# Hybrid encoder layer on eight cores: small loads behind x^T, four key tiles together, a query tile moved ahead of the other half's sums, channel matrices formed among the f tiles

## The chip, the cores and the metric

The kernel runs on the 8 cores of one Trainium2 chip. Two cores share one of the 4 batch rows: each computes the output for 1024 of the 2048 positions and keeps the keys, values and Fourier inputs of all 2048. Nothing is exchanged between cores. The metric is the device time in microseconds (us) of the slowest core; smaller is better.

## The reference

One layer of a bidirectional encoder, batch 4, 2048 positions, 2048 channels:

```
u = rmsnorm(x);  [q | k | v | f] = u @ W_in            # 1024 | 256 | 256 | 1024 channels
q, k = axial_rope(rmsnorm_per_head(q)), axial_rope(rmsnorm_per_head(k))
a_out = rmsnorm(softmax(q k^T / sqrt(128)) v)          # 8 query heads, 2 key heads
f_out = rmsnorm(Re(fft2(f over positions, channels of a group)) @ w_fmix)   # 8 groups of 128
h = x + concat(a_out, f_out) @ W_out
up = conv3(rmsnorm(h) @ W_up);  h = h + (silu(gate) * val) @ W_down
y = rmsnorm(h)
```

## The kernel before

The program is one list of operations, written in program order and given to five engines: PE (TensorE), ACT (ScalarE), DVE (VectorE), POOL (GpSimd) and SP (SyncE, whose queue issues DMAs; POOL issues the weight loads, which cast to bf16). Each engine runs its own operations in exactly the order of the list. A recording layer adds the semaphore waits from the keys that each operation reads and writes. All matmuls are recorded by the helper at line 213 (`mm`), transposes at 217, ACT operations at 229, DVE operations at 235 to 257, DMAs at 260. The order of everything is therefore the order of the code, and an operation that waits holds up all that stands behind it on its engine.

**P1, own half of x.** x^T arrives in 16 tiles of 128 channels x 1026 positions through 4 staging buffers (`x_load`, on SP, apart from two on ACT). `x_conv` squares a tile on ACT and scales and casts it on DVE into `uO`. For each of the 16 tiles PE runs seven 512-column matmuls (positions 0 to 895 against the f weights, block 3 of W_in in pieces tagged `wk`) and `x_stat`, nine one-column matmuls that sum the squares. Tile k + 4 is loaded after tile k is converted. Among the steps stand: at k = 7 the loads of `ident` (the identity matrix for transposes) and of the gains `gq_bc` and `gk_bc` (each broadcast to 128 partitions); at k = 13 `rope_fill(4)`, which loads the first four rotary tables and multiplies them by the gain on POOL; at k = 14 the five pieces of the k/v weights (`wv`). After the loop `x_r1` turns the sums into the 1/rms per position, and block 0 of W_in (first half of q) is loaded.

**P2, projections.** The last own f tile; then the k/v projection of own position tiles 0 to 4 together (for each of 16 channel tiles five matmuls, into PSUM banks 2 to 6), `kv_post` of tiles 0 to 3, tile 5 alone into bank 2, `kv_post` of 4 and 5, tiles 6 and 7. `kv_post` copies V, normalises the key tile (`qk_post`: squares, Ln and Exp on ACT, five DVE operations with the rotary table) and leaves the transposes on PE to a list `pend`; `flush(2)` runs the oldest of these. `rope_fill(3)` loads the next table into the buffer that came free. Then nine query tiles of the first half of the heads with `oth_step` between them (load and conversion of the other half of x, `uR`), eight f tiles of the second 512 channels with the rest of `oth_step`, the remaining `x_stat` of the other half and its `x_r1`; then alternately a query tile (`q_tile`, second half of the heads) and a key tile of the other half. Then `fold_pair`: eight times two f tiles of the other half (32 matmuls), which DVE folds with the own half by eight operations into `f_lo` and `f_hi`.

**P3, attention.** 128 steps p; a head has 8 of them. Step p: `s_pair(p)` (two 512-column matmuls and one Exp of 1024 columns on ACT), one item of the list `fill` in some steps, `pv_pair(p - 2)` (eight matmuls of 129 columns; with the last pair of a head four DVE operations). `fill` holds four `ab_unit` (the 128 x 128 channel matrices `AB` of two groups each: four 128-column matmuls and two DVE operations), 32 `z_unit` (the DFT over positions: four matmuls of 257 columns and a DVE cast), and five steps for the two halo positions: `halo_s` (32 matmuls of 8 columns and an Exp), `halo_pv` (32 of 129 columns), `halo_tr`, `halo_f` (32 of one column) and `halo_ss` (a DVE square, one matmul, two DVE operations). Items are taken in steps 0 and 1, then where p mod 8 is 1, 2, 4 or 6 up to step 71, from 72 on where it is 1, 2 or 5. Step 69 contains `attn_fin`: a DVE sum, Ln and Exp on ACT, four DVE scalings of 1024 columns. At step 72 four `atail` (eight transposes and one DVE operation each) are put into `fill` at every other place. From step 100 on `out_mm` and its followers stand in steps of their own. The projections and the FFN behind (P4 to P7) are not touched.

Of the kernel before, what the change touches and what calls it, by code (L numbers as in the profile page):

```python
# [138 lines left out]
def build_program():  # L139
# [33 lines left out]
    with es:  # L173
# [363 lines left out]
        for k in range(16):  # L537
# [3 lines left out]
            if k == 7:  # L541
                dma("sp", ident, ident_d, [], [("ident", 0)], "c_ident")
                dma("sp", gq_bc, gq_d.partition_broadcast(128), [], [("gq_bc", 0)], "c_gq")
                dma("sp", gk_bc, gk_d.partition_broadcast(128), [], [("gk_bc", 0)], "c_gk")
            if k in paced:
                load_win_pieces(3, [2], "wk", [[("uO", k)]], i=s3, p0=3 + (k + 1) // 2, k0=5 + k)
            if k == 13:
                rope_fill(4)
# [39 lines left out]
        for k in range(16):  # L588
            for t in range(5):
                mm(ps(2 + t), uO[:, k, t * 128:(t + 1) * 128], w2[:, k, :], k == 0, k == 15,  # L590
                   [("uO", k), ("wv", k), ("slot", s2)], [("ps", 2 + t)])
# [3 lines left out]
        psacc_ctr[0] = 0  # L595
        bank = proj(own_lhs(5 * 128), 128, uOk, s2)
        flush(2)
        kv_post(4, 6)
        kv_post(5, bank)
        for t in range(6, 8):  # L600
# [21 lines left out]
        while done[1] < 16:  # L622
            x_stat(False, done[1], None)
            done[1] += 1
        x_r1(False)
        assert (s2, s1, s4) == (1, 2, 0)
        for t in range(8):
            q_tile(t, 1, s1)
            kv_tile(8 + t, s2)
# [46 lines left out]

        fold = {}
        for t in range(4):
            fold_pair(t, 1, s4)
        for t in range(4):  # L680
            fold_pair(t, 0, s3b)

# [33 lines left out]

        def ab_unit(i):
            def go():
                b = z_bank()
                for g in (2 * i, 2 * i + 1):  # L720
                    for a in range(2):
                        c = (2 * (g % 2) + a) * 128
                        mm(ps(b)[:, c:c + 128], ccs[:, a, :], wfb[:, g * 128:(g + 1) * 128], True, True,
                           [("ccs", 0), ("wfb", 0)], [("ps", b)])
                pv = ps(b).rearrange("p (g a d) -> p g a d", g=2, a=2)
                ks = [("AB", 2 * i), ("AB", 2 * i + 1)]
                copy_any(1, AB[:, 2 * i:2 * i + 2, 0:2, :], pv, [("ps", b)], ks)
                tsc(AB[:, 2 * i:2 * i + 2, 2, :], pv[:, :, 1, :], -1.0, None, ALU.mult, None, [("ps", b)], [("ABm", i)])
            return go
# [97 lines left out]
        fill = collections.deque([ab_unit(i) for i in range(4)])  # L827
        for g in range(8):
# [749 lines left out]
```

How the kernel before makes its waits and increments, by code:

```python
        def emit(engname, eng):  # L1400
            seen = {}
            for o_ in S_.per[engname]:
                for d in o_.deps:
                    if d.stream:
                        k = ("d", d.stream)
                        val = d.sval
                        sem = stream_sems[d.stream]
                    else:
                        g = (d.sigval - 1) // SEM_GEN
                        k = ("e", d.eng, g)
                        val = d.sigval - g * SEM_GEN
                        sem = eng_sems[d.eng][g]
                        if seen.get(("e", d.eng, g + 1), 0) > 0:
                            continue
                    if seen.get(k, 0) >= val:
                        continue
                    seen[k] = val
                    eng.wait_ge(sem, val)
                if o_.fn is None:
                    continue
                ins = o_.fn(eng)
                if o_.stream:
                    ins.then_inc(stream_sems[o_.stream], 16)
                elif o_.signal:
                    g = (o_.sigval - 1) // SEM_GEN
                    ins.then_inc(eng_sems[o_.eng][g], 1)
```

## Time and profile before

| what | us |
|---|---|
| runs of the kernel before, median of three | 1540.74 |
| fastest of these | 1540.3 |
| the profiled execution, its own time | 1540.67 |
| its span on the slowest core (core 5), first to last instruction | 1539.1 |
| spans of the eight cores | 1532.3 to 1539.1 |
| PE busy | 1460.5 |

How to read it: the profile is of one execution on the slowest core. Busy time is counted per engine; PE is busy in 95% of the span, so what can be won is mostly in its idle stretches and in stretches where its granted clock is low. The clock column gives the granted clock as a share of full speed: 1.00 is 2.4 GHz and 0.50 is 1.2 GHz. In square brackets behind a row stands the idle time of the engine ahead of it and what ended it. The chain of waits follows the last instruction back to what released each step.

### The profile page before, as it was taken

What the parts mean: (1) busy time and instruction counts of PE and PEld (TensorE: products, weight loads), DVE (VectorE), ACT (ScalarE), POOL (GpSimd) and SP (SyncE); (2) the same over time, 40 slices, a digit from 0 to 9 for tenths busy, and PEclk for the clock granted to TensorE, in tenths of its full rate; (3) what the DMA queues carried; (4) which work ended last, traced back from release to release, by engine and by line L of the source; (5) the groups of instructions that cost most, each with busy time, mean ns of one, the idle gap of its engine ahead of it and who ended that gap; (6) DMA issues with size and microseconds to landing.
All of it is one profiled execution on the core that took longest, in us unless ns stands there. A gap on an engine that the chain in (4) does not pass through costs nothing.

```text
span 1539.1 us, 25354 instructions; the slowest of 8 cores (1532.3 to 1539.1 us)
## 1 busy us (share of the span) xinstructions
PE 1460.5 (95%) x10115; PEld 884.7 (57%) x10115; DVE 707.4 (46%) x979; ACT 455.5 (30%) x795; POOL 69.7 (5%) x97
## 2 busy tenths in 40 slices
PE   5789899899879998999999999999999999999996
PEld 2344444567658665666654466664456665446655
DVE  2166377634455548444442244443234444223477
ACT  3256351377763222222210022220012222002244
POOL 1112110000000000000000000000000000000000
PEclk9899999999989999999999999999999999999999
DMA  9886314301407622253234442524444424255205
GB/s 217 155 192 170 79 32 91 56 1 38 102 1 189 114 56 55 56 101 65 55 69 82 93 86 55 97 42 82 75 90 77 89 42 83 53 100 108 56 13 207
DMA packets 44117, 131.74 MB, mean 86 GB/s; under 512 B 3809, under 2 KB 15074, under 8 KB 43874
## 3 DMA queue, kind: packets, MB, share of 16 engines
q0 software_dynamic: 23856, 90.44, 32.1%
q1 hardware_dynamic: 19858, 38.63, 7.8%
q10 hardware_dynamic: 288, 1.05, 0.4%
q8 instruction: 82, 1.34, 0.3%
q14 instruction: 33, 0.27, 0.1%
HBM read 212.16 MB, written 8.39 MB: 143 GB/s over the span
## 4 chain that ended last, share of the span: by engine, by line
PE 88%; DMA 4%; DVE 4%; issue 2%; ACT 1%; SPq 0%; DVEq 0%; ACTq 0%; POOL 0%; POOLq 0%
PE psum L213 87%; DMA arena<-xT_own 2%; DVE arena L235 2%; ACT arena L229 1%; DVE arena L241 1%; DMA arena<-xT_oth 1%; PE psum L217 1%; DMA arena<-rope 1%; DVE arena L907 0%; DVE arena L239 0%; DVE arena L257 0%; SPq L260 0%; DVE arena L252 0%; DVEq L1418 0%; DVEq L173 0%
## 5 line engine op out<-in xcount | busy, mean ns | idle before, releaser
L213 PE MATMUL psum<-arena 128*128 128x344 bf16 (+8 forms) x9881 | 1451.7, 307 | 67.2 <-ACT arena L229 19.9
L213 PEld LDWEIGHTS psum<-arena 128*128 128x128 bf16 x9881 | 869.3, 98 | 631.5 <-issue 97.0
L241 DVE SCALAR_TENSOR_TENSOR arena<-psum,arena 128x1026 f32<-128x1026 f32 (+1 forms) x208 | 248.8, 1203 | 352.1 <-ACT arena L229 331.8
L229 ACT ACTIVATE arena<-psum,arena 128x1026 f32<-128x1026 f32 (+6 forms) x127 | 130.0, 1026 | 761.0 <-PE psum L213 760.3
L235 DVE TENSOR_TENSOR arena<-psum,arena 128x512 f32<-128x512 f32 (+8 forms) x250 | 163.4, 658 | 284.9 <-PE psum L213 222.2
L229 ACT ACTIVATE arena<-arena 128x4 f32<-128x4 f32 (+11 forms) x284 | 156.8, 566 | 203.9 <-DVE arena L235 137.5
L229 ACT ACTIVATE arena<-psum 128x1024 bf16<-128x1024 f32 (+5 forms) x271 | 170.6, 665 | 108.7 <-PE psum L213 71.0
L235 DVE TENSOR_TENSOR arena<-arena 128x256 f32<-128x256 f32 (+10 forms) x265 | 168.7, 666 | 41.4 <-ACT arena L229 17.3
L245 DVE TENSOR_SCALAR arena<-arena 128x1024 bf16<-128x1024 f32 (+5 forms) x49 | 33.5, 705 | 69.1 <-DMA arena<-xT_own 38.6
L241 DVE SCALAR_TENSOR_TENSOR arena<-arena 128x342 bf16<-128x342 f32 (+4 forms) x100 | 55.5, 602 | 4.7 <-ACT arena L229 3.0
L260 POOL DMA_DIRECT2D arena<-wup x22 | 16.4, 743 | 561.3 <-PE psum L213 540.6
L257 DVE CAST arena<-psum 128x257 bf16<-128x257 f32 (+2 forms) x37 | 17.2, 466 | 48.1 <-PE psum L213 47.5
L427 POOL TENSOR_TENSOR arena<-arena 128x256 f32<-128x256 f32 x34 | 28.1, 833 | 148.5 <-DMA arena<-rope 148.5
L260 POOL DMA_DIRECT2D arena<-wdn x14 | 10.6, 756 | 363.9 <-PE psum L213 363.9
L217 PEld LDWEIGHTS psum<-arena 128*128 128x128 bf16 (+2 forms) x234 | 17.2, 103 | 13.8 <-issue 6.6
L217 PE MATMUL psum<-arena 128*128 128x128 bf16 (+2 forms) x234 | 21.7, 227 | 2.5 <-DVE arena L235 2.5
L229 ACT ACTIVATION_READ_ACCUMULATOR arena<-psum 128x1 f32 (+1 forms) x108 | 22.9, 212 | 0.0
L260 POOL DMA_DIRECT2D arena<-wout x4 | 3.0, 742 | 250.4 <-PE psum L213 143.7
L260 POOL DMA_DIRECT2D arena<-win x18 | 11.1, 625 | 44.0 <-DVE arena L245 29.4
L249 DVE TENSOR_REDUCE arena<-arena 128x4 f32<-128x512 bf16 (+1 forms) x18 | 11.4, 632 | 1.7
L252 DVE RECIPROCAL arena<-psum 128x4 f32<-128x4 f32 (+1 forms) x17 | 3.1, 179 | 10.0 <-PE psum L213 10.0
L907 DVE COPY arena<-psum 128x1024 f32<-128x1024 f32 x4 | 4.9, 1225 | 6.0 <-PE psum L213 6.0
(22 smaller groups left out, 16.5 us busy)
## 6 DMA issues: line engine op xcount, KB each, us to landing
arena<-wup POOLq DMA_DIRECT2D x22, 2048.0 KB, 14.3
arena<-wdn POOLq DMA_DIRECT2D x12, 1536.0 KB, 10.6
arena<-xT_nat SPq DMA_DIRECT2D x16, 513.0 KB, 12.6
arena<-win POOLq DMA_DIRECT2D x4, 2048.0 KB, 26.3
arena<-xT_oth SPq DMA_DIRECT2D x16, 512.0 KB, 5.4
arena<-wout POOLq DMA_DIRECT2D x4, 2048.0 KB, 21.2
arena<-xT_own SPq DMA_DIRECT2D x14, 513.0 KB, 11.4
y<-arena SPq DMA_DIRECT2D x12, 384.0 KB, 3.0
```

Of the source, the lines that this page charges most:

```text
L213: return S_.op("pe", lambda e: e.matmul(out, lhsT, rhs, start=start, stop=stop, skip_group_check=skip), reads, writes)
L217: return S_.op("pe", lambda e: e.transpose(out, in_, idn), reads, writes)
L229: return S_.op("act", lambda e: e.activation(out, in_, func, **kw), reads, writes)
L235: return dve(lambda e: e.tensor_tensor(out, in0, in1, op), reads, writes)
L241: return dve(lambda e: e.scalar_tensor_tensor(out, in0, scalar, in1, op0, op1), reads, writes)
L245: return dve(lambda e: e.tensor_scalar(out, in0, s1, s2, op0), reads, writes)
L249: return dve(lambda e: e.tensor_reduce(out, in_, AX.X, ALU.add), reads, writes)
L252: return dve(lambda e: e.reciprocal(out, in_), reads, writes)
L257: return dve(lambda e: e.tensor_copy(out, in_), reads, writes)
L260: return S_.op(eng, lambda e: e.dma_start(out=out, in_=in_, **kw), reads, writes, stream=stream)
L427: S_.op("pool", lambda e, i=i, gb=gb: e.tensor_tensor(ropet[i], ropet[i], gb, ALU.mult), [("ropet", i), gk_], [("ropet", i)])
L907: dve(lambda e, src=pout: e.tensor_copy(fcp, src), pk, [("fcp", 0)])
```

## The change

Four edits, all of them in the order of the program; no buffer changes its place.

1. **Small loads.** `ident`, `gq_bc`, `gk_bc` and the first four rotary tables are recorded at k = 15 of P1, behind the last x^T load, in the order `gk_bc`, four tables, `ident`, `gq_bc`. With them the four POOL products of the tables stand behind the five `wv` pieces, no longer ahead of them.
2. **Four key tiles together.** Own tiles 0 to 3 (banks 2 to 5) together, then `kv_post` of these, then tiles 4 to 7 one by one, starting with bank 6.
3. **Query tile ahead.** The first `q_tile` of the second half of the heads stands ahead of the last `x_stat` of the other half and its `x_r1`.
4. **Channel matrices.** `ab_unit` leaves `fill`: unit t stands behind `fold_pair(t, 0)`, in PSUM bank 7, and ACT makes both copies (the negated one by its scale). `fill` starts with the z units of groups 4 to 7, then 0 to 3, so all that stands in it comes four items earlier.

```diff
-            if k == 7:
+            if k == 15:
+                dma("sp", gk_bc, gk_d.partition_broadcast(128), [], [("gk_bc", 0)], "c_gk")
+                rope_fill(4)
                 dma("sp", ident, ident_d, [], [("ident", 0)], "c_ident")
                 dma("sp", gq_bc, gq_d.partition_broadcast(128), [], [("gq_bc", 0)], "c_gq")
-                dma("sp", gk_bc, gk_d.partition_broadcast(128), [], [("gk_bc", 0)], "c_gk")
             if k in paced:
                 load_win_pieces(3, [2], "wk", [[("uO", k)]], i=s3, p0=3 + (k + 1) // 2, k0=5 + k)
-            if k == 13:
-                rope_fill(4)
...
         for k in range(16):
-            for t in range(5):
+            for t in range(4):
...
         for t in range(4):
             kv_post(t, 2 + t)
-        psacc_ctr[0] = 0
-        bank = proj(own_lhs(5 * 128), 128, uOk, s2)
-        flush(2)
-        kv_post(4, 6)
-        kv_post(5, bank)
-        for t in range(6, 8):
+        psacc_ctr[0] = 4
+        for t in range(4, 8):
             kv_tile(t, s2)
...
-        while done[1] < 16:
-            x_stat(False, done[1], None)
-            done[1] += 1
-        x_r1(False)
         for t in range(8):
             q_tile(t, 1, s1)
+            if t == 0:
+                while done[1] < 16:
+                    x_stat(False, done[1], None)
+                    done[1] += 1
+                x_r1(False)
             kv_tile(8 + t, s2)
...
+        def ab_unit(i):
+            for g in (2 * i, 2 * i + 1):
+                for a in range(2):
+                    c = (2 * (g % 2) + a) * 128
+                    mm(ps(7)[:, c:c + 128], ccs[:, a, :], wfb[:, g * 128:(g + 1) * 128], True, True,
+                       [("ccs", 0), ("wfb", 0)], [("ps", 7)])
+            pv = ps(7).rearrange("p (g a d) -> p g a d", g=2, a=2)
+            ks = [("AB", 2 * i), ("AB", 2 * i + 1)]
+            act(AB[:, 2 * i:2 * i + 2, 0:2, :], pv, AF.Copy, [("ps", 7)], ks)
+            act(AB[:, 2 * i:2 * i + 2, 2, :], pv[:, :, 1, :], AF.Copy, [("ps", 7)], [("ABm", i)], scale=-1.0)
...
         for t in range(4):
             fold_pair(t, 0, s3b)
+            ab_unit(t)
...
-        def ab_unit(i):
-            def go():
-                b = z_bank()
...
-                copy_any(1, AB[:, 2 * i:2 * i + 2, 0:2, :], pv, [("ps", b)], ks)
-                tsc(AB[:, 2 * i:2 * i + 2, 2, :], pv[:, :, 1, :], -1.0, None, ALU.mult, None, [("ps", b)], [("ABm", i)])
-            return go
...
-        fill = collections.deque([ab_unit(i) for i in range(4)])
-        for g in range(8):
+        fill = collections.deque()
+        for g in (4, 5, 6, 7, 0, 1, 2, 3):
```

The queue of SP in P1, before (`xT_own` are the tiles of x^T, `gq` and `gk` the gains):

```order
L260 DMA arena<-g1T 128x16
L260 DMA arena<-xT_own 128x1026 x10
L260 DMA arena<-ident 128x128
L260 DMA arena<-gq 128x256
L260 DMA arena<-gk 128x256
L260 DMA arena<-xT_own 128x1026 x4
L260 DMA arena<-rope 128x256 x11
```

and now:

```order
L260 DMA arena<-g1T 128x16
L260 DMA arena<-xT_own 128x1026 x14
L260 DMA arena<-gk 128x256
L260 DMA arena<-rope 128x256 x4
L260 DMA arena<-ident 128x128
L260 DMA arena<-gq 128x256
L260 DMA arena<-rope 128x256 x7
```

The last four tiles of x^T no longer stand behind three small loads. On POOL, at the same place, the four products of the tables (L427) and the weight pieces (`win`; the two pieces of 1024 and the three of 2048 columns are `wv`, 4x2048 is a whole block), as the difference prints them:

```order
 L260 DMA arena<-win 128x512 x2
-L260 DMA arena<-win 128x1024 x7
+L260 DMA arena<-win 128x1024 x9
+L260 DMA arena<-win 128x2048 x3
 L427 TENSOR_TENSOR arena<-arena 128x256 x4
-L260 DMA arena<-win 128x1024 x2
-L260 DMA arena<-win 128x2048 x3
 L260 DMA arena<-win 128x4x2048 x2
```

The `wv` pieces now come ahead of the products. The third place is PE between the last f tile of the second 512 channels and the first key tile of the other half (512-column matmuls are projections, 16 to a tile; the one-column ones are `x_stat`, eight to a tile of x), as the difference prints it:

```order
 L213 MATMUL psum<-arena 128x1 x8
 L213 MATMUL psum<-arena 128x512 x16
-L213 MATMUL psum<-arena 128x1 x24
-L213 MATMUL psum<-arena 128x512 x64
+L213 MATMUL psum<-arena 128x1 x8
+L213 MATMUL psum<-arena 128x512 x16
+L213 MATMUL psum<-arena 128x1 x16
+L213 MATMUL psum<-arena 128x512 x48
```

A query tile of 16 matmuls now stands ahead of the last 16 sums. The fourth place is DVE around `attn_fin` in attention, before (the 128x4 sum and the four 128x1024 scalings are `attn_fin`'s; then comes `halo_pv` with its 8x2 reciprocal; the 128x32 product, much further down, is the square of `halo_ss`):

```order
L249 TENSOR_REDUCE arena<-arena 128x4
L245 TENSOR_SCALAR arena<-arena 128x1024 x4
L252 RECIPROCAL arena<-psum 8x2
L235 TENSOR_TENSOR arena<-psum,arena 8x256
L252 RECIPROCAL arena<-psum 128x4
...
L257 COPY arena<-psum 128x16
L235 TENSOR_TENSOR arena<-psum,arena 128x8x128
L235 TENSOR_TENSOR arena<-arena 128x32
```

and now:

```order
L257 CAST arena<-psum 128x16
L257 COPY arena<-psum 128x16
L249 TENSOR_REDUCE arena<-arena 128x4
L245 TENSOR_SCALAR arena<-arena 128x1024 x4
L235 TENSOR_TENSOR arena<-arena 128x32
L249 TENSOR_REDUCE arena<-psum 128x4
```

and PE in steps 69 to 71 now (the 128x32 matmul is that of `halo_ss` in step 70, which reads the square; 128x512 x2 is `s_pair`, 128x129 x8 is `pv_pair`):

```order
L213 MATMUL psum<-arena 128x512 x2
L213 MATMUL psum<-arena 128x129 x8
L213 MATMUL psum<-arena 128x512 x2
L213 MATMUL psum<-arena 128x32
L213 MATMUL psum<-arena 128x129 x8
L213 MATMUL psum<-arena 128x512 x2
```

The square of `halo_ss` has moved to directly behind the four scalings on DVE, and the matmul that reads it stands one step behind the one that contains `attn_fin`; all five halo steps now lie ahead of step 72, and the four `atail` follow in steps 73, 74, 77 and 81.

## Rows read from the trace of the kernel before

**Rows 1.** The page: its span.
```profile
span 1539.1 us, 25354 instructions; the slowest of 8 cores (1532.3 to 1539.1 us)
```

**Rows 2.** Timeline of SP, then DMA issues with us to landing, P1.
```profile
31.59 0.73 SPq L260 DMA_DIRECT2D arena<-gk  x1
32.53 8.16 SPq L260 DMA_DIRECT2D arena<-xT_own  x4
...
arena<-gk SPq DMA_DIRECT2D x1, 128.0 KB, 10.6
```

**Rows 3.** Windows of P1: length, PE, PEld, DVE, ACT, POOL busy, clock, DMA share, GB/s.
```profile
38.90:42.20 3.30, 1.95 (x19) 1.00 (x16) 0.76 (x1) 1.06 (x1) 0.00 (x0) 1.00 0.68 124
42.20:46.40 4.20, 0.00 (x0) 0.00 (x0) 0.00 (x0) 0.00 (x0) 0.00 (x0) 0.88 0.98 237
```

**Rows 4.** Timeline of PE, end of P1: start, us, operation, idle before and releaser.
```profile
39.85 1.88 PE L213 MATMUL psum<-arena 128*128 128x512 bf16 x16 [0.88 <-DVE arena L245]
47.51 9.32 PE L213 MATMUL psum<-arena 128*128 128x512 bf16 x64 [5.78 <-DVE arena L245]
```

**Rows 5.** Timeline of POOL, end of P1 (table products, weight loads).
```profile
52.05 2.93 POOL L427 TENSOR_TENSOR arena<-arena 128x256 f32<-128x256 f32 x4 [15.82 <-DMA arena<-rope]
54.94 3.46 POOL L260 DMA_DIRECT2D arena<-win  x6
```

**Rows 6.** Timeline of PE, own key tiles.
```profile
83.58 3.61 PE L213 MATMUL psum<-arena 128*128 128x512 bf16 x16 [2.10 <-DVE arena L235]
...
96.59 0.37 PE L217 MATMUL psum<-arena 128*128 128x128 bf16 x2 [2.04 <-DVE arena L235]
96.76 5.22 PE L213 MATMUL psum<-arena 128*128 128x512 bf16 x16
```

**Rows 7.** The chain of waits, own key tiles: start, us, what.
```profile
84.40 9.54 DMA arena<-rope
...
102.08 3.45 PE psum L213 x16
```

**Rows 8.** Timeline of PE around the other half's last sums.
```profile
165.74 0.35 PE L213 MATMUL psum<-arena 128*128 128x1 bf16 x8 [3.15 <-ACT arena L229]
167.65 16.05 PE L213 MATMUL psum<-arena 128*128 128x1 bf16 x72 [1.55 <-ACT arena L229]
```

**Rows 9.** Timelines of PE, then DVE, at the start of attention.
```profile
289.26 0.59 PE L213 MATMUL psum<-arena 128*128 128x512 bf16 x2 [0.94 <-ACT arena L229]
...
288.63 2.50 DVE L235 TENSOR_TENSOR arena<-arena 128x512 bf16<-128x512 f32 x4
291.05 0.69 DVE L257 CAST arena<-psum 128x512 bf16<-128x512 f32 x1
291.65 0.42 DVE L245 TENSOR_SCALAR arena<-psum 128x256 bf16<-128x256 f32 x1
300.02 0.45 DVE L257 CAST arena<-psum 128x257 bf16<-128x257 f32 x1 [2.23 <-PE psum L213]
```

**Rows 10.** Windows of the first two heads (columns as in rows 3).
```profile
292.21:302.06 9.85, 9.85 (x81) 7.11 (x81) 3.19 (x7) 5.12 (x6) 0.00 (x0) 0.71 1.04 180
311.91:321.76 9.85, 9.50 (x99) 6.70 (x98) 3.96 (x8) 7.85 (x9) 0.00 (x0) 1.00 0.01 2
```

**Rows 11.** Timelines of DVE, ACT and PE around `attn_fin` (step 69).
```profile
379.54 2.74 DVE L245 TENSOR_SCALAR arena<-arena 128x1024 bf16<-128x1024 f32 x4 [2.02 <-ACT arena L229]
...
377.93 1.02 ACT L229 ACTIVATE arena<-psum 128x1024 bf16<-128x1024 f32 x1 [0.28 <-PE psum L213]
378.85 0.59 ACT L229 ACTIVATE arena<-arena 128x4 f32<-128x4 f32 x2
...
374.52 10.66 PE L213 MATMUL psum<-arena 128*128 128x129 bf16 x148 [0.35 <-DVE arena L235]
```

**Rows 12.** Timeline of DVE: the reciprocals that end two heads in a row.
```profile
403.41 0.18 DVE L252 RECIPROCAL arena<-psum 128x4 f32<-128x4 f32 x1
411.88 0.18 DVE L252 RECIPROCAL arena<-psum 128x4 f32<-128x4 f32 x1 [4.77 <-PE psum L213]
```

More of the change, by code:

```diff
@@ L715, in own_map @@
             return [(0, 128, 1024 - col0, -1)]
-        def ab_unit(i):
-            def go():
-                b = z_bank()
[L720 to L726, printed above, removed]
-                copy_any(1, AB[:, 2 * i:2 * i + 2, 0:2, :], pv, [("ps", b)], ks)
-                tsc(AB[:, 2 * i:2 * i + 2, 2, :], pv[:, :, 1, :], -1.0, None, ALU.mult, None, [("ps", b)], [("ABm", i)])
-            return go
         def fold_at(par, a, t, g):
```

## The prediction, made before the changed kernel was timed

> **What bounds the kernel now.** I read the page first: a span of 1539.1 us [rows 1], with PE busy for most of it, so a change of order can win only where PE waits or runs at the low clock. Its own time was 1540.67 us, 1.6 us around the span, 0.07 us from the median of 1540.74; the sum below is made against 1540.67. Then I read the chain of waits and the timeline of PE for the first 470 us, since nothing behind attention moves. Five places touch this change: 5.78 us of PE idle in P1 for x^T tile 12 [rows 4], 2.10 and 2.04 us among the key tiles [rows 6], 3.15 and 1.55 us at the other half's last sums [rows 8], 0.94 and 2.36 us at the start of attention [rows 9], and step 69 of attention, where PE does not wait at all today [rows 11]. Last the windows, for the clock.
>
> **Small loads.** Tile 12 was issued at 32.53 behind `gk`, which landed at 31.59 + 10.6 = 42.2 [rows 2]. The window ahead of that landing, 3.3 us long, shows the DMA engines at 0.68 and 124 GB/s, the one behind it at 0.98 and 237 [rows 3]: x^T stood behind loads that could not fill the engines. If SP's queue is served roughly in order, tiles 12 to 15 come 3.3 us earlier. If the small loads cost only their bytes, 288 KB at 237 GB/s, it is 1.2 us. PE then waits some 2.5 us instead of 5.78. Whether its clock still falls cannot be told: it was low after 2.04 and not after 2.10 [rows 6]. The 9.32 us for the last 64 matmuls hold 2.0 us of low clock (four tiles at the 1.88 us of the row ahead, less the overlap of its end, are 7.3) [rows 4]. Bounds 1.2 and 3.3 + 2.0 = 5.3; I take **-3.5**, near the row of the stalled window.
> The rotary tables now follow behind tile 15 and share the engines with `wv`. On POOL the `wv` pieces come ahead of the table products, so they need not wait until 54.94 [rows 5] and start about 51, with five issues of 3.5 us in all; `wv` was not waited for before, so this wins nothing now. Block 0 of W_in stands behind the products; I put it at some 55 instead of 57.6, so no loss unless the tables are very late (a rival).
> The Trainium skill (DMA: Bandwidth & Descriptors, Issuing engines are not separate DMA queues) says that loads issued from different engines end up on the same 16 engines and interleave, which speaks for the bytes-only price, since moving a load frees no engine. The half-idle window speaks against it, and the sum would be 2.3 us higher by that rule.
>
> **Four key tiles.** PE waits 2.10 us for bank 2 before tile 5 [rows 6]. Now tile 4 goes to free bank 6 while the posts run, and bank 2 is wanted 3.45 us (16 matmuls, so 0.216 each [rows 7]) later than the posts can begin, against 2.6 us that the first post needs: **-2.1** (1.5 to 2.1).
> The transposes of tile 4 stand behind 128 matmuls of this stage both before and now, and waited 2.04 us for a table whose load took 9.54 us [rows 7]; the tile behind them ran at the low clock, 5.22 instead of 3.61 us [rows 6]. The posts now begin 16 matmuls (3.45 us) earlier, of which PE itself gains 2.1, so 1.35 us of the 2.04 go, and with 0.7 us left the clock should hold: up to 1.35 + 1.6 = 2.95. The load may take longer, and the idle may be filled less: **-2.5** (0 to 3.6).
>
> **Query tile ahead.** PE waits 3.15 + 1.55 us for the squares of tiles 14 and 15 [rows 8]. 16 matmuls, 3.45 us, now fill this; 1.5 us of wait (4.70 + 0.35 - 3.45) remain, set by the DMA of x. The 16.05 us behind it hold 64 matmuls and 8 small ones, 14.1 us at full clock, so 1.95 us of low clock. After 1.5 us of idle it should mostly hold: -1.5. Behind the query tile its five DVE operations stand ahead of the `x_r1` of the other half, so the first key tile's post starts some 1.4 us later; each pair of tiles has more slack than that. **-5.0** (3.4 to 5.4).
>
> **Channel matrices.** PE's work is the same: 16 matmuls of 128 columns, a quarter of 0.216 us each, 0.9 us in all, now among the folds, where PE is the bound. At attention's start PE waits for DVE, which ends the folds at 291.1 and then must cast and scale (0.69 and 0.42) before bank 6 is free [rows 9]; a z unit needs only its 0.45 cast, 0.6 us less. PE also has more to do until then (two z units of four or five matmuls of 257 columns, 0.48 us, instead of two channel units, 0.22). ACT makes the copies while it idles. So 1.2 us of idle go. The first 9.85 us of attention have a mean clock of 0.71 [rows 10]: 5.7 us at half, 2.85 us lost. Some 2 us of idle remain, with an even chance for the clock: -1.4. Together **-2.6** (1.0 to 4.0).
>
> **What moves up in attention.** This is the cost. `halo_ss` is now the item of step 70. Its square on DVE stands behind the four scalings of `attn_fin`, which wait for Ln and Exp on ACT (378.85) and run from 379.54 for 2.74 us [rows 11], so to 382.3; with the square and its signal PE can go on at 382.5. But PE reaches that matmul one step after step 69's scores, which ended just before the Exp at 377.93 [rows 11]: 377.8 + 0.45 (`pv_pair`, 8 times 129 columns) + 0.43 (scores, 2 times 512) = 378.7, at most 379.1. PE and, one Exp later, ACT stand for 3.4 to 3.8 us where PE worked 10.66 us without a pause [rows 11]. A fall of the clock, as after 2.36 us, adds about 1.6. Bounds 0 (if ACT ran further ahead) and 3.8 + 3.1; I take **+5.0**.
> Also `halo_pv`, `halo_tr`, `halo_f` and `halo_ss` now lie in heads where PE is the bound (9.50 of 9.85 us [rows 10]) and no longer in those behind step 72, of which one without fill takes 411.88 - 403.41 = 8.47 us [rows 12] with PE free for about 0.8: **+0.8** (0 to 1.5).
>
> **Sum.** -3.5 - 2.1 - 2.5 - 5.0 - 2.6 + 5.0 + 0.8 = -9.9, so 1540.67 - 9.9 = **1530.8 us**. All gains at their least and costs at their most give about +0.8 (1541.5); the reverse, with the halo stall at 3.4, -17 (1523.7).
>
> **Rivals.**
> *Bytes only.* The small loads cost what they weigh: P1 gives 1.2, not 3.5. For it: `ident` and the gains are only 288 KB. Against it: the window at 124 GB/s. Time 1530.8 + 2.3 = 1533.1.
> *No stall at the halo sum.* ACT or DVE runs ahead and PE passes step 70 freely. For it: ACT has some idle in each head. Against it: the scalings alone take 2.74 us and stand ahead of the square in DVE's order. Time 1530.8 - 5.0 = 1525.8.
> *Longer fall.* The stall at step 70 keeps the clock low through the heads behind it, or the posts behind `attn_fin` are late too; the place is the same, the price 5 us more, and the query tile's gain is as forecast. 1536.
> *Tables late (slower than before).* The four products on POOL stand ahead of block 0 of W_in, and their loads share the engines with `wv`. If those loads land 7 us apart, the block is issued at about 83 instead of 57.6, and its 14 us of data hold up the first query tile, wanted about 88, by some 13 us. That outweighs the 9.9 from a spacing of about 6 us on. For it: one table took 9.54 us under such load [rows 7]. Against it: these were in flight together with tile 15 before and all there at 52.05 [rows 5]. Time 1544.
>
> **How the numbers follow.** Forecast 0.57; bytes only 0.20; no stall 0.11; longer fall 0.09; tables late 0.03. The likeliest gives 1530.8. The range takes the first three whole and most of the fourth with the unknown clocks: 1524.5 to 1538.0. About 2% (31 us) is what a measurement of this kernel can tell from no change, and no case comes near it on either side: faster by over 2% 0.01, within 2% 0.98, slower by over 2% 0.01.
>
> **What would show it.** P1: `gk` behind tile 15, x^T tile 12 converted near 43 instead of 46.5, PE idle before it 2 to 3 us. Key tiles: the 2.10 us wait gone, the later one under 1 us. Other half: one wait of about 1.5 us behind a query tile. Start of attention: the wait for DVE under 2 us. Step 70: a wait of PE for DVE of 3.4 us or more inside the ninth head, behind the four scalings, and a ninth head about as long as before or longer, though its fill is light. The prediction is wrong if that wait is missing, if tile 12 lands as late as before, or if PE waits for W_in block 0.

## The result, and the profile after

The changed kernel takes 1538.99 us (median), the kernel before 1541.26 in the same set of runs; the ratio is 0.9979, 95% interval [0.9971, 0.9988], so 3.2 us less. Forecast were 9.9 us less and a range that ended at 1538.0. The direction was right, a third of the size came, and the time is outside the range by 1 us. Ratios are of the runs in which no core was disturbed, whose median is 1538.01 us here, at the very edge of the range; the medians given are of all runs.

In the profiled execution of the changed kernel core 1 is the slowest. Its page:

```profile
span 1538.5 us, 25351 instructions; the slowest of 8 cores (1526.7 to 1538.5 us)
```

This answers to [rows 1]; the two spans differ by only 0.6 us, less than the ratio says, since the slowest core of one execution is a draw from eight. The stages are therefore compared by the mean over the eight cores of some events of the trace (us from each core's start; one execution each). "End of P1" is the start of DVE's L246 scaling in `x_r1` of the own half, "tile 8" the 2x2 transposes of query tile 8, the others are reciprocals that end heads.

| event | before | after | difference |
|---|---|---|---|
| end of P1 | 54.98 | 50.08 | -4.9 |
| tile 8, first heads | 140.38 | 134.41 | -6.0 |
| tile 8, second heads | 235.49 | 226.38 | -9.1 |
| first head of attention | 299.70 | 289.54 | -10.2 |
| eighth head | 369.41 | 360.71 | -8.7 |
| ninth head | 380.91 | 376.75 | -4.2 |
| twelfth head | 408.14 | 403.59 | -4.6 |
| span | 1534.90 | 1532.39 | -2.5 |

Ten microseconds are won up to the first head where 15.7 were forecast (the four gains of the prediction together); 5.6 are given back around the halo work, where 5.8 were forecast. The stages in turn, all on core 1.

P1, timeline of SP, then of PE (start, us, operation, idle before it):

```profile
29.27 11.64 SPq L260 DMA_DIRECT2D arena<-xT_own  x6
40.95 0.92 SPq L260 DMA_DIRECT2D arena<-gk  x1
```
```profile
43.55 1.88 PE L213 MATMUL psum<-arena 128*128 128x512 bf16 x16 [1.47 <-DVE arena L245]
45.70 1.88 PE L213 MATMUL psum<-arena 128*128 128x512 bf16 x16 [0.27 <-DVE arena L245]
48.18 3.63 PE L213 MATMUL psum<-arena 128*128 128x512 bf16 x32 [0.61 <-DVE arena L245]
```

Against [rows 4], the largest wait is 1.47 us, not 5.78, and no tile behind it runs slow (1.88 us for each 16). And the two windows of [rows 3], in which the DMA engines were at 0.68 and PE stood:

```profile
38.90:42.20 3.30, 2.75 (x29) 1.48 (x26) 0.76 (x1) 1.06 (x1) 0.00 (x0) 1.00 0.98 223
42.20:46.40 4.20, 2.59 (x20) 1.38 (x21) 1.51 (x2) 2.12 (x2) 0.00 (x0) 1.00 0.99 265
```

The engines are full in both, 223 GB/s where there were 124. [Rows 3] are of one core, though. On the eight cores together, from 30 to 46 us, the engines of the kernel before were busy too, 0.98 on the mean, but what they carried was low, 214 GB/s on the mean where the changed kernel has 251. Of the two stretches of 4 us from 34 to 42 us one lies at 96 to 146 GB/s on seven cores (232 on core 1), and the busy share in it is low on cores 3 and 5 only (0.58 and 0.68) and 0.91 to 1.04 on the other five; in the changed kernel none lies below 214. So the loss is mostly a lower rate of busy engines and only in part their idleness. Key tiles, to be read against [rows 6]:

```profile
77.63 0.27 PE L217 MATMUL psum<-arena 128*128 128x128 bf16 x2 [0.50 <-ACT arena L229]
79.28 0.27 PE L217 MATMUL psum<-arena 128*128 128x128 bf16 x2 [1.37 <-DVE arena L235]
79.40 5.30 PE L213 MATMUL psum<-arena 128*128 128x512 bf16 x16
...
84.65 3.62 PE L213 MATMUL psum<-arena 128*128 128x512 bf16 x16
```

The wait of 2.10 us for bank 2 and that of 2.04 for tile 4's table are gone. There are new ones at the transposes of tiles 0 and 1, 1.87 us together on every core, and the tile behind them is slow on three of the eight cores (5.30 against 3.62 us). In the kernel before (core 5) the same four transposes stood behind the wait for bank 2 and one projection, and did not wait:

```profile
87.03 0.39 PE L217 MATMUL psum<-arena 128*128 128x128 bf16 x4
```

A slow tile is not new either: it stood behind the 2.10 us on cores 1 and 6 (5.29 and 5.30 us) and behind the 2.04 us on core 5. Around the other half's last sums, against [rows 8]:

```profile
158.95 17.25 PE L213 MATMUL psum<-arena 128*128 128x512 bf16 x80 [2.94 <-DMA arena<-win]
```
```profile
158.95:162.50 3.55, 3.55 (x9) 1.28 (x10) 0.75 (x1) 1.06 (x1) 0.95 (x1) 0.50 0.00 1
```

The waits for squares are gone. In their place the query tile waits 2.94 us for its own weights, `win` block 1 (0.96 to 3.87 us over the cores), and the second fence, a window, shows the clock behind it at 0.50. Start of attention, against [rows 9]:

```profile
284.80 9.94 PE L213 MATMUL psum<-arena 128*128 128x257 bf16 x101 [1.78 <-DVE arena L257]
```

One wait of 1.78 us and a first head at full clock (9.94 us for its first 101 matmuls), where the same core of the kernel before has 0.94 and 2.36 us and 11.01 us for the 101 matmuls. Last the halo sum in step 70, timelines of DVE and of PE:

```profile
371.63 2.74 DVE L245 TENSOR_SCALAR arena<-arena 128x1024 bf16<-128x1024 f32 x4 [2.27 <-ACT arena L229]
374.28 0.18 DVE L235 TENSOR_TENSOR arena<-arena 128x32 bf16<-128x32 f32 x1
```
```profile
366.25 4.50 PE L213 MATMUL psum<-arena 128*128 128x129 bf16 x72 [0.69 <-DVE arena L235]
374.61 5.35 PE L213 MATMUL psum<-arena 128*128 128x32 bf16 x31 [3.86 <-DVE arena L235]
```

The square stands behind the four scalings and PE waits 3.86 us for it, 3.86 or 3.87 on every core, with a clock of 0.50 over the next 3.39 us on core 1: the stall as the prediction described it, where [rows 11] show 148 matmuls without a pause.

### The profile page after: what moved, and what is told of

Its sections match the earlier page's. It is cut to its first block, busy times and chain, and to the rows that moved or that the text cites. A ratio compares the mean times of both kernels' runs of the same rounds, so it can differ in the third digit from the quotient of the medians.

```text
span 1538.5 us, 25351 instructions; the slowest of 8 cores (1526.7 to 1538.5 us)
## 1 busy us (share of the span) xinstructions
PE 1463.5 (95%) x10115; PEld 886.7 (58%) x10115; DVE 704.7 (46%) x971; ACT 459.1 (30%) x803; POOL 69.5 (5%) x97
## 4 chain that ended last, share of the span: by engine, by line
PE 88%; DMA 4%; DVE 4%; issue 2%; ACT 1%; DVEq 0%; SPq 0%; ACTq 0%; POOL 0%; POOLq 0%
PE psum L213 87%; DMA arena<-xT_own 3%; DVE arena L235 2%; DMA arena<-win 2%; ACT arena L229 1%; DVE arena L241 1%; PE psum L217 1%; DVE arena L901 0%; DVE arena L245 0%; DVE arena L239 0%; DMA arena<-rope 0%; DVE arena L257 0%; DVE arena L252 0%; DVEq L1412 0%; DVEq L173 0%
## 5 line engine op out<-in xcount | busy, mean ns | idle before, releaser
L213 PEld LDWEIGHTS psum<-arena 128*128 128x128 bf16 (+1 forms) x9881 | 871.1, 98 | 628.2 <-issue 93.3
L229 ACT ACTIVATE arena<-arena 128x4 f32<-128x4 f32 (+12 forms) x284 | 156.7, 566 | 199.7 <-DVE arena L235 137.6
L229 ACT ACTIVATE arena<-psum 128x1024 bf16<-128x1024 f32 (+7 forms) x279 | 174.1, 660 | 111.0 <-PE psum L213 70.3
L427 POOL TENSOR_TENSOR arena<-arena 128x256 f32<-128x256 f32 x34 | 27.5, 822 | 129.9 <-DMA arena<-rope 129.9
L257 DVE CAST arena<-psum 128x257 bf16<-128x257 f32 (+1 forms) x33 | 14.4, 438 | 41.3 <-PE psum L213 41.3
L260 POOL DMA_DIRECT2D arena<-win x18 | 11.5, 645 | 55.3 <-DVE arena L245 41.6
## 6 DMA issues: line engine op xcount, KB each, us to landing
arena<-wdn POOLq DMA_DIRECT2D x12, 1536.0 KB, 10.2
```

The source lines that it names most:

```text
L213: return S_.op("pe", lambda e: e.matmul(out, lhsT, rhs, start=start, stop=stop, skip_group_check=skip), reads, writes)
L229: return S_.op("act", lambda e: e.activation(out, in_, func, **kw), reads, writes)
L257: return dve(lambda e: e.tensor_copy(out, in_), reads, writes)
L260: return S_.op(eng, lambda e: e.dma_start(out=out, in_=in_, **kw), reads, writes, stream=stream)
L427: S_.op("pool", lambda e, i=i, gb=gb: e.tensor_tensor(ropet[i], ropet[i], gb, ALU.mult), [("ropet", i), gk_], [("ropet", i)])
```

## The experiments

### Each edit alone

Each of the four in the kernel before, nothing else.

Small loads:

> The kernel before with the small loads alone moved behind x^T. Theory (each edit acts by its own wait): as in the changed kernel, the own half's sums end 4 to 5 us earlier in the mean over the cores (50 instead of 55 us from the span's start), the 2.10 and about 2.0 us waits of PE among the own key tiles stay, and the whole is 3 to 5 us faster than the kernel before. Rival (the earlier start is eaten by the DMA behind it, since W_in block 1 and the other half's x^T come no earlier): the gain at the end of P1 is there but under 2 us of it are left when the first key tile of the other half starts.

Four key tiles:

> The kernel before with four key tiles together alone. Theory (the wait moved rather than went): the 2.10 us wait for bank 2 and the 2.04 us wait at the transposes of tile 4 are gone, but PE now waits 1.5 to 2 us at the transposes of tiles 0 and 1, which stand one projection earlier, with the low clock behind it; the own key tiles are 1 to 2.5 us shorter. Rival (my prediction's step): 4 us or more shorter, in which case the small gain of this stage in the changed kernel comes from the moved loads.

Query tile:

> The kernel before with the query tile ahead of the last sums alone. Theory (the query tile waits for its own weights, block 1 of W_in): PE stands 2.5 to 3.5 us before the query tile and the clock falls, so this stage gains 0.5 to 3 us instead of the 5.0 forecast. Rival (block 1 was late only because all before it had become earlier): here block 1 is there, the wait before the query tile is under 1 us, and the stage gains 4 us or more.

Channel matrices:

> The kernel before with the channel matrices among the folds alone. Theory: PE waits 3.5 to 4 us for DVE at halo_ss in step 70, with a fall of the clock behind it; attention's start gains 1 to 3 us and the ninth head loses 4 to 5 us, the whole is 3 to 6 us slower than the kernel before. Rival (the loss in the changed kernel comes with its other edits, by the phase of the clock): within 1 us of the kernel before.

| edit alone | ratio, 95% interval | what its stage shows |
|---|---|---|
| small loads | 0.9962 [0.9951, 0.9973] | end of P1 4.1 us sooner than before |
| four key tiles | 0.9988 [0.9979, 0.9998] | P1 to tile 8 2.5 us shorter |
| query tile | 0.9992 [0.9979, 1.0005] | stage between the tiles 8 3.2 us shorter in this execution; see below |
| channel matrices | 1.0032 [1.0020, 1.0044] | start of attention 1.1 us shorter, ninth head 4.5 longer |

The four add up to -0.26%, the whole change is -0.21%: they hardly touch one another, and each can be judged by itself. The first is the gain, the last a loss. By the ratio the first is worth 5.9 us (4.2 to 7.6), more than the 4.1 of its stage; its profiled execution was the slowest of its kernel (1542.40 us, the others 1534.8 to 1537.5), and the end of P1 is 4.7 us sooner than in the three other kernels of this table. With the last alone PE's row in step 70 is on core 2

```profile
382.61 5.34 PE L213 MATMUL psum<-arena 128*128 128x32 bf16 x31 [3.87 <-DVE arena L235]
```

### The halo sum

First the fourth edit taken back, edits 1 to 3 kept:

> The changed kernel without its fourth edit: small loads, four key tiles and the query tile ahead, with the channel matrices in attention as before. Theory (the edits act apart, and the fourth alone costs 4.9 us): 6 to 9 us faster than the kernel before, about 5 us faster than the changed kernel. Rival (the fourth edit's start-of-attention gain is lost too, so undoing it gives less): 3 to 5 us faster than the kernel before.

Measured: 0.9952 [0.9937, 0.9968]. Three edits are better than four. Next `halo_ss` alone was moved out of step 70, behind the tail's blocks:

```diff
-        fill.extend([halo_s, halo_pv, halo_tr, halo_f, halo_ss])
+        fill.extend([halo_s, halo_pv, halo_tr, halo_f])
...
                     fill.insert(2 * tl + 1, atail(tl, tl * 128))
+                fill.append(halo_ss)
```

> The changed kernel with halo_ss taken out of step 70 and put behind the four atail items (step 82). Theory (PE waits in step 70 for the square behind the four scalings): the 3.9 us wait and the low clock behind it are gone, the ninth head, 16.0 us between the reciprocals that end the eighth and the ninth, falls to 10.5 to 11.5, and the end of attention comes 4 to 6 us earlier. Rival (the wait only moves: attn_fin's scalings hold up the next DVE step, or the transposes of the first atail in step 73 wait instead): a wait of over 2 us of PE for DVE within three steps, and under 3 us gained.

Measured: 0.9951 [0.9935, 0.9967], 0.28% below the changed kernel's ratio. The wait in step 70 is gone, but another has come in step 82, 3.16 us on every core: the wait moved as the rival had it, twelve steps on and not within three, and with a gain left. Its timelines of DVE and PE, core 1:

```profile
381.80 0.69 DVE L235 TENSOR_TENSOR arena<-psum,arena 128x512 f32<-128x512 f32 x1
382.60 0.69 DVE L241 SCALAR_TENSOR_TENSOR arena<-arena 128x512 bf16<-128x512 f32 x1
383.39 0.69 DVE L249 TENSOR_REDUCE arena<-arena 128x4 f32<-128x512 bf16 x1
384.00 0.18 DVE L235 TENSOR_TENSOR arena<-arena 128x32 bf16<-128x32 f32 x1
```
```profile
384.32 9.23 PE L213 MATMUL psum<-arena 128*128 128x32 bf16 x81 [3.16 <-DVE arena L235]
```

The square is again the last of a row on DVE, now the posts that end the tenth head. The third form leaves all four last halo items until step 72, in the order of the kernel before, and keeps everything else of the fourth edit:

```diff
-        fill.extend([halo_s, halo_pv, halo_tr, halo_f, halo_ss])
+        fill.append(halo_s)
...
             if p == 72:
+                fill.extend([halo_pv, halo_tr, halo_f, halo_ss])
```

> All four edits, but the last four halo items are kept out of the row of fill until step 72 and put in front of the blocks of the tail there, as in the kernel before; only halo_s is left in the first half of attention. Theory (the channel matrices' edit is good for the start of attention, and its whole loss is where halo_ss stands and what it makes PE wait for): no wait of PE for DVE of over 1 us at a 128x32 matmul anywhere, P1 and start of attention as in the changed kernel, and 1 to 2.5 us less than the kernel with edits 1 to 3 alone, so 1531 to 1533.5 us, 0.5 to 0.65% under the kernel before. Rival (the channel matrices win nothing that lasts: ACT and the folds pay for them, or the first heads give it back): within 1 us of the kernel with edits 1 to 3.

and beside it, against the same runs of the kernel before, edits 1 to 3 once more:

> Edits 1 to 3 without the channel matrices' edit once more, beside the kernel that keeps it and holds the halo work back, so that both are compared with the same runs of the kernel before: 1533.9 us in its first run, ratio 0.9952. It should come within 0.1% of that again.

Measured: 0.9937 [0.9924, 0.9949] with the halo work held back, 0.9943 [0.9929, 0.9957] without the fourth edit. In the first PE waits 1.78 us at the start of the first head and then on no core a whole microsecond up to 400 us, and its start of attention is that of the changed kernel (second tile 8 to the first head's reciprocal 63.16 us on the mean, 64.36 in the other). So this microsecond is in the trace, but the two times are not told apart (medians of 1534.51 and 1536.40 us, intervals that overlap for the most part). This form is the best that was tried: 0.63% below the kernel before, three times what the change gave.

### The small loads

Two halves of the first edit. In one, `ident` and `gq` go behind x^T and `gk` stays ahead of tile 12:

```diff
             if k == 7:
+                dma("sp", gk_bc, gk_d.partition_broadcast(128), [], [("gk_bc", 0)], "c_gk")
+            if k == 15:
                 dma("sp", ident, ident_d, [], [("ident", 0)], "c_ident")
                 dma("sp", gq_bc, gq_d.partition_broadcast(128), [], [("gq_bc", 0)], "c_gq")
-                dma("sp", gk_bc, gk_d.partition_broadcast(128), [], [("gk_bc", 0)], "c_gk")
```

> The kernel before with ident and gq loaded behind x^T, but gk, one third of the loads' descriptors' time or more, left ahead of x^T tile 12, with the table products where they were. Theory of the queue (SP's queue is served roughly in order, and the x^T tiles stand behind each small load for as long as it cannot fill the engines): the gain is a part only, 1.5 to 3 us at the end of P1 against 4.1 for all three, with PE's wait for tile 12 between 1.5 and 4.5 us. Rival (the last broadcast load, gk, alone sets it, since the engines were busy until its turn): under 1 us. Rival (bytes only): 0.8 us.

In the other all three stay and only the tables' loads and products move (`rope_fill(4)` from k = 13 to k = 15, behind `wv`):

> The kernel before with only the four table loads and their products on POOL moved behind the wv pieces; ident, gq and gk stay ahead of x^T tile 12. It is the other half of the first edit. Theory (all of the first edit's gain is the small loads'): PE's wait for tile 12 stays at 5 to 6 us, the end of P1 moves by under 0.5 us and the time by under 0.1%. Rival (the four table loads in SP's queue between the x^T tiles also hold them up): the end of P1 comes 1 us or more earlier.

Measured: `gk` alone ahead 0.9981 [0.9971, 0.9991], only the tables moved 1.0001 [0.9992, 1.0011], against 0.9962 with the whole edit. All of the gain is the small loads', and by the ratios two of the three bring half of it. PE's longest wait for x^T at the end of P1 is 5.8 us in the mean over the cores with only the tables moved (5.2 in the kernel before), 3.7 with `gk` ahead and 2.0 with all behind; with `gk` ahead it scatters from 1.8 to 6.8 us over the cores, so the half is a mean of cores that win nearly all and cores that win nothing. The end of P1 itself is a poor measure here: it came 2.2 us later with the tables moved, in a kernel whose time is the same, so the profiles of this set of runs seem to stand about 2 us later there; against that kernel, `gk` alone ahead is 2.6 us sooner.

### Key tiles: hold a third post back

In the changed kernel `flush(3)`, not `flush(2)`, at tile 4, so that PE does not reach the transposes of tiles 0 and 1 so soon.

> The changed kernel with only the transposes of key tile 0 behind the projection of tile 4, those of tile 1 one projection later (flush(3) in place of flush(2) there). Theory (PE waits for the posts of tiles 0 and 1, which stand one projection too early): of the 0.50 and 1.37 us waits the second is gone, the clock holds on most cores, and the own key tiles are 1.4 to 3 us shorter. Rival (tile 4's table is late then, as before the change, since PE arrives earlier): a new wait of over 1 us for DVE at the transposes of tile 3 or 4, under 1 us gained.

Measured: 0.9993 [0.9968, 1.0018], no gain. The timelines of PE, DVE and POOL on core 1 show where the wait went:

```profile
87.22 3.61 PE L213 MATMUL psum<-arena 128*128 128x512 bf16 x16
92.81 0.27 PE L217 MATMUL psum<-arena 128*128 128x128 bf16 x2 [1.97 <-DVE arena L235]
```
```profile
89.63 2.32 DVE L235 TENSOR_TENSOR arena<-arena 128x256 f32<-128x256 f32 x3 [2.46 <-POOL arena L427]
```
```profile
88.80 3.00 POOL L427 TENSOR_TENSOR arena<-arena 128x256 f32<-128x256 f32 x4 [3.49 <-DMA arena<-rope]
```

The wait at tiles 0 and 1 is down to 0.5 us (0.6 on one core), and the transposes of tile 5 wait 1.97 us. They do not wait for the posts of the group, as those of tiles 0 and 1 did, but for a rotary table: DVE's post waits for POOL's product, and POOL for the load. This is the rival of the expectation. The waits behind tiles 0 and 1 sum to 1.64 us on the mean of the cores here and to 0.14 in the changed kernel, so the 1.4 us saved come back at the tables.

### The query tile: what sets that stage

Block 1 of W_in was issued at 135.36 on core 1, behind two products of rotary tables on POOL, some 10 us after the last query matmul that read its buffer. So it was put right behind those matmuls:

```diff
             bank = proj(own_lhs(t * 128, rows), rows, uOk, si)
+            if mid is not None:
+                mid()
             flush(2)
...
-            q_tile(t, 0, s0)
+            q_tile(t, 0, s0, (lambda: s1s.append(load_win(1, slot=s0))) if t == 8 else None)
```

> The changed kernel with the load of W_in block 1 recorded right behind the matmuls of query tile 8 of the first heads, ahead of the last two products of rotary tables on POOL. Theory (the query tile ahead waits for this block, and its load is issued some 2.3 us after its buffer came free, behind a product that waits for its table): the block is issued and lands 1.5 to 2.5 us earlier, PE's wait in front of the query tile shrinks by as much, and attention starts 1 to 3 us earlier. Rival (the block is limited by what the DMA engines carry beside it, the last tiles of the other half of x, whose landing is then as much later): the wait shifts from the query tile to the sums behind it, and under 0.7 us is gained.

Measured: 0.9978 [0.9967, 0.9988], the same as the changed kernel. The wait in front of the query tile is gone, and on core 1 this stands in the f tiles instead:

```profile
146.16 23.57 PE L213 MATMUL psum<-arena 128*128 128x1 bf16 x136 [2.77 <-ACT arena L229]
```

PE waits for the squares of an x^T tile that is late: block and x^T share the engines, and the earlier one of the two makes the other late. The issues of the changed kernel from 135 to 160 us, with their time to landing, say the same:

```profile
arena<-win POOLq DMA_DIRECT2D x1, 2048.0 KB, 23.5
arena<-xT_oth SPq DMA_DIRECT2D x4, 512.0 KB, 13.8
```

To show it, block 1 was then loaded to a quarter only. Three quarters of the weights of the second heads are left out, so only the times mean something:

```diff
-            dma("pool", slots[i], win_d[:, blk * 8192:(blk + 1) * 8192], [], [("slot", i)], f"slot{i}",
+            n = 2048 if blk == 1 else 8192
+            dma("pool", slots[i][:, :n], win_d[:, blk * 8192:blk * 8192 + n], [], [("slot", i)], f"slot{i}",
```

once in the changed kernel and once in it with the third edit taken back, and beside them the latter with whole loads:

> All four edits, with block 1 of W_in loaded to a quarter only (the rest of its slot keeps block 0), so that the query tile ahead of the other half's sums never waits for its own weights and the x^T tiles share the DMA engines with 0.5 MB, not 2.1. Theory (the stage from the last query tile of the first heads to that of the second was bound by what the DMA engines carry, and that took the query tile's gain): the waits of 1 to 4 us in front of that query tile and those for the squares of the x^T tiles go, and the stage is 88.5 to 90.5 us instead of 92.0 (with 1.5 us or less of wait at its entry), the time 1.5 to 4 us less than the changed kernel's. Rival (x^T alone sets it, by its buffers): the wait at the query tile is gone, and a like wait for ACT stands in its place; the stage 91 to 92.5 us.

> The same cut, with edits 1, 2 and 4 only: the other half's last sums stand ahead of the query tile again. Theory: without block 1's bytes the x^T tiles come earlier, and the two waits for squares of 3.15 and 1.55 us shrink to 1 to 2.5 us together, with a full clock; so the edit that was made to cover them is worth little here too, and the stage is 0.5 to 2.5 us longer than in the kernel with all four edits and the same cut. Rival (the waits for squares are ACT's own pace and not the data's): they stay at 4 to 5 us, and the edit's value here is the 3.4 to 5.4 us of the prediction.

> Edits 1, 2 and 4 with whole loads: the query tile's edit taken back from the changed kernel. By what it did alone (0.08%), the changed kernel should be 0 to 3 us faster than this one, so 1538.5 to 1542 us here; the waits for squares are back at 4 to 5 us. Rival (the prediction's own term holds once edits 1 and 2 have brought the stage forward): 1543 to 1544 us.

| kernel | whole loads | block 1 cut to a quarter |
|---|---|---|
| with the query tile ahead | 0.9979 [0.9971, 0.9988] | 0.9931 [0.9914, 0.9948] |
| without | 0.9983 [0.9973, 0.9993] | 0.9955 [0.9936, 0.9974] |
| the edit is worth | 0.04% | 0.24% |

(The first cell is of the first set of runs, the other three are of one set, on one chip.) With the cut the stage between the two tiles 8 takes 87.8 us on every core with the edit and 91.2 on every core without: 3.3 us, with no scatter. With whole loads it takes 93.7 us on the mean of seven kernels with the edit and 94.5 of six without, and single cores lie between 88.9 and 97.6. The fence has first the row of the kernel with the edit and the cut, then, of the one without, PE's timeline and the window behind its wait, all on core 1:

```profile
135.10 33.06 PE L213 MATMUL psum<-arena 128*128 128x1 bf16 x216
```
```profile
157.84 15.83 PE L213 MATMUL psum<-arena 128*128 128x1 bf16 x72 [1.50 <-ACT arena L229]
```
```profile
157.84:161.80 3.96, 3.96 (x18) 1.57 (x19) 0.34 (x2) 0.42 (x2) 0.00 (x0) 0.57 0.00 0
```

33 us without a pause in the first. In the second, 1.50 us of wait, and about as much again through a clock at 0.57. The wait is 1.50 us on every core and is not the data's: DVE had scaled the last x^T tile at 151.29 us, and the DMA share is 0.13 from 150 to 155 us. It is ACT's order, in which the last square stands behind ACT's part of the last f tile, and that waits for PE (core 1):

```profile
156.06 0.69 ACT L229 ACTIVATE arena<-psum,arena 128x512 bf16<-128x512 f32 x1 [2.02 <-PE psum L213]
156.65 1.05 ACT L229 ACTIVATE arena<-arena 128x1024 bf16<-128x1024 f32 x1
```

The expectation had a wait like this one, but with a full clock behind it and 0.5 to 2.5 us for the stage. So where the data are there the edit gives 3.3 us, two thirds of the 5.0 it was costed at, and in the real kernel they are not there: the data cost this stage 3 to 6 us (94.5 against 91.2, 93.7 against 87.8), and the order on PE only chooses in front of what it waits.

## Why the prediction was wrong in size

Terms as the prediction had them, and the mean over cores. Stages are means over all kernels with an edit against all without it, where there are several.

| term | forecast | measured |
|---|---|---|
| small loads | -3.5 | -4.1 alone, -4.9 in the change |
| key tiles, both | -4.6 | -2.2 |
| query tile | -5.0 | -0.8 (by the ratios -0.6 and -1.2) |
| channel matrices, start | -2.6 | -1.0 |
| halo sum and halo work | +5.8 | +5.6 |

With -4.9 for the first these add up to -3.3 us; the ratio gives -3.2. That the two meet so well is in part luck: with the same edits P1 ends at 50.1 to 52.2 us from kernel to kernel, and the time from there to the first tile 8 is 82.8 to 84.5. The one profiled execution of the changed kernel has a smaller gain among the key tiles (1.1 us), a short stage with the query tile (3.1 us less than before, not 0.8) and gives 2.0 back behind the twelfth head, where no edit acts; what these 2.0 us are was not separated.

Two sums of the prediction are off without bearing on the rest. "All gains at their least and costs at their most" is -7.1 + 8.4 = +1.3 us, so 1542.0 and not 1541.5. And the 3.46 us of [rows 5] are six issues, block 0's among them, not five.

**Small loads.** The place and the bound were right. Tile 12 was converted at 42.53 ("near 43"), `gk` left behind x^T, and taking two of three loads away gives half. The reason given fits two cores only: "loads that could not fill the engines" was read from the slowest core, and on most of the others the engines were busy at about half their rate. It was mis-sized by about a microsecond: the choice was "-3.5" between 1.2 and 5.3. PE's longest wait fell by 3.4 us on the mean (5.2 to 1.8), as forecast, and the clock's share belonged in the term beside it. The rival "bytes only" (1.2 us) falls. The rule of the Trainium skill that the prediction weighed (DMA: Bandwidth & Descriptors, Issuing engines are not separate DMA queues) says that loads started by different engines share the same 16 DMA engines and interleave. It was no guide to the price here, since the small loads and x^T are all issued by SP: these runs show that 288 KB cost 4 to 5 us, while the engines carried 214 GB/s on the mean of the cores from 30 to 46 us and 251 without them.

**Key tiles.** What failed is "-2.1" for bank 2. The wait is gone, but 1.87 us of wait at the transposes of tiles 0 and 1 stand in its place, on every core of nine profiles with this edit (1.85 to 1.89), so 0.2 us were won. The prediction compared the free bank with the "2.6 us that the first post needs" and did not ask for the transposes, which need the posts whole. On core 1 the group's last matmul ends at 73.7 us (77.14 less a projection of 3.45), and the transposes of tiles 0 and 1 find their posts done 3.9 and 5.6 us later; in the kernel before, 2.10 us of wait and 3.45 of projection lay between, 5.55 us, and now only the 3.45. Of "-2.5" the wait held and the clock did not: the waits behind those transposes fell from 2.1 us on the mean to 0.14 in the changed kernel (2.1 to 0.3 over all kernels, more than the 1.35 priced), while a tile at the low clock stands on three of eight cores before and after. The two together, 0.2 and 1.8, are nearly the stage's 2.2 us.

**Query tile.** The step that failed is "1.5 us of wait (4.70 + 0.35 - 3.45) remain, set by the DMA of x", and the clock term that rests on it. It treated the arrival of the last x^T tiles as fixed and the query tile's weights as there. The weights were not: their load ended last. Subtracting 16 matmuls from a wait holds only if the matmuls can run during it. With the bytes cut, the edit gives 3.3 us, just under the low end of the forecast's bounds (3.4 to 5.4).

**Start of attention.** The mechanism was right (wait under 2 us, full clock), the size too large. The "2.85 lost" to the clock was read from the slowest core, where the first 101 matmuls took 12.25 us; on the other seven they took about 11, against 9.49 at full clock (three cores of the kernel with edits 1 to 3, behind the same 2.36 us), so half of that was to be had. The units' own 0.9 us on PE, now among the folds, was named and not charged, and the first head has z units in their place: 9.94 us at full clock where it had 9.49.

**Halo sum.** Right in place, in cause and in size: forecast "3.4 to 3.8" of wait behind the four scalings, measured 3.86 and 3.87, with the clock at 0.50 after it on core 1. "No stall" and "longer fall" fall. The ninth head ends 16.0 us after the eighth, 11.5 before. "Tables late" did not come: the first query tile did not wait for block 0.

**The range** ended at 1538.0 though the prediction's own worst case of all terms lay at 1541.5; it left no room for several terms failing the same way. Three of the four gains did: of the 12.2 us that they promised together 4.0 came, for key tiles and query tile because another wait stood right behind the one removed.

## What to carry to other kernels

Before a wait on one engine is priced as won, list every input of the instruction that is to fill it and the time at which each arrives: an order on PE wins little in a stage whose length is set by what the DMA engines carry, and the cheap test for that is to cut one load's bytes and see whether the stage shortens and its scatter over the cores goes. A small load in front of a stream costs what it keeps the stream from carrying, not what it weighs. Where work leaves the front of a fill queue, all that stands behind it moves up too; look at where the last item lands, above all where it needs the result of an engine with a row of posts in front: holding those items back makes the change worth 0.63% here and not 0.21%.

## What was not expected of the hardware

The length of a wait did not tell whether PE's clock fell. At the start of attention a wait of 1.78 us was followed by a head at full speed (9.94 us) on every core that shows that wait, while 1.50 us at the other half's sums was followed by 3.96 us at a mean clock of 0.57, and 1.37 us among the key tiles by one slow tile on three cores and none on others. In [rows 6] 2.10 us had no fall behind it, but on cores 1 and 6 of the same execution the same wait had (5.29 and 5.30 us for a tile that takes 3.61). The second wait at the start of attention is 2.36 us on every core of the kernel before and of the one with edits 1 to 3, and in one execution of the latter the 101 matmuls behind it took 9.49 us on three cores and 10.8 to 12.3 us on the other five. What differs ahead of these waits was not separated by any run.

Cutting one load of 2.1 MB to a quarter made the stage's length the same on all eight cores (87.8 to 87.9 us), where it had been 88.9 to 94.3 in the changed kernel. The scatter was thus that of the loads and not of the computing engines.
